# Prompt attention: block maxima of the selected branch first, the pick of blocks applied afterwards

### What does this kernel compute?

```python
s_c = jnp.einsum('bqgrd,bngd->bqgrn', qi, kc) * scale
m_c = (cmp_end[None, :] <= t[:, None])[None, :, None, None, :]
p_c = _masked_softmax(s_c, m_c, (-1,))
imp = jnp.sum(p_c, axis=3)          # then summed over the 2 compressed keys of each block
...
score = jnp.where(valid, imp + jnp.where(forced, FORCE_BONUS, 0.0), -FORCE_BONUS)
_, idx = lax.top_k(score, n_top)    # 8 of 16 blocks of 64 keys
...
p_s = _masked_softmax(s_s, m_s, (-2, -1))   # keys of the picked blocks, causal
p_w = _masked_softmax(s_w, m_w, (-1,))      # sliding window of 512
return gt[..., 0:1] * o_c + gt[..., 1:2] * o_s + gt[..., 2:3] * o_w
```

### Which lines change?

The rough maxima of the selected branch come before those of the window. They no longer have a mask added: VectorE takes a maximum for each block of 64 keys into `BM`, and when the pick is known, adds the pick's mask to the 16 block maxima of each head and takes the maximum of those. The causal edge of the last 128 keys is added on TensorE by one more product per head (identity times the causal table). The mask of 1024 columns (`SMASK`) and its causal add are gone. The pick (`select`) runs after the window's second maximum instead of before the first one of the selected branch. `conv_scale` runs after `rows` instead of after the window's last maximum. The compressed scores' product with the 0/1 mask is kept for the first tile alone. The compressed scores of the next phase come one unit earlier.

```diff
         def maxima(m):
-            return [("cmp", m)] + [(WINDOW, m, r) for r in range(R)] + [("turn", m)] + \
-                [(SELECTED, m, r) for r in range(R)] + [("rows", m)]
+            return [("cmp", m)] + [(SELECTED, m, r) for r in range(R)] + [("turn", m)] + \
+                [(WINDOW, m, r) for r in range(R)] + [("rows", m)]
...
-            todo = [("cmpv", m)] + (maxima(m + 1) if m + 1 < N_PH else [])
+            ahead = maxima(m + 1) if m + 1 < N_PH else []
+            todo = [("cmpv", m)] + ahead
             if m:
-                todo.insert(0, ("ov", m - 1, WINDOW))
-                todo.insert(2, ("ov", m - 1, SELECTED))
-                if m % G == 0:
-                    todo.insert(3, ("out", m // G - 1))
-                todo.insert(4 if m % G == 0 else 3, todo.pop(1))
+                outs = [("out", m // G - 1)] if m % G == 0 else []
+                todo = [("ov", m - 1, WINDOW)] + ahead[:1] + [("ov", m - 1, SELECTED)] + outs + [("cmpv", m)] + ahead[1:]
...
                 elif kind == "rows":
-                    pe.wait_ge(a_dve, taken((SELECTED, m, R - 1)))
+                    pe.wait_ge(p_mx, m + 1)
+                    pe.wait_ge(a_dve, taken((WINDOW, m, R - 1)))
...
+                        edge = kind == SELECTED and 4 * h + w // P > i
                         mm = pe.matmul(PS[:, b + h, 0:w], QQ[g][:, item[2], tile_q], KK[kind][g][:, at:at + w],
-                                       start=True, stop=True)
+                                       start=True, stop=not edge)
+                        if edge:
+                            mm = pe.matmul(PS[:, b + h, w - P:w], IDR[:, :], CAUSR[:, :], start=False, stop=True)
...
-                link(dve.tensor_tensor(sc, sc, cmm[:, None, :].to_broadcast([P, R, NB]), ALU.mult))
+                if i == 0:
+                    link(dve.tensor_tensor(sc, sc, cmm[:, None, :].to_broadcast([P, R, NB]), ALU.mult))
...
-                w = 2 * (i + 1)
                 link(dve.tensor_scalar(MX[:, :, 0:16], ST[:, None, 160:176].to_broadcast([P, R, 16]), BIG, None, ALU.mult))
-                link(dve.tensor_scalar(SMASK[:, 0:w * 64].rearrange("p (b t) -> p b t", t=64),
-                                       ST[:, 160:160 + w, None].to_broadcast([P, w, 64]), BIG, None, ALU.mult))
-                d = SMASK[:, i * P:(i + 1) * P]
-                link(dve.tensor_tensor(d, d, ATC[:, AC_CAUS:AC_CAUS + P], ALU.add))
+
+            def chosen_maximum(m):
+
+                w = 2 * (m // G + 1)
+                dve.wait_ge(a_dve, taken((SELECTED, m, R - 1)))
+                link(dve.tensor_tensor(BM[:, :, 0:w], BM[:, :, 0:w], MX[:, :, 0:w], ALU.add))
+                link(dve.tensor_reduce(ST[:, 180:184], BM[:, :, 0:w], AX.X, ALU.max))
+                dve.tensor_scalar(MX[:, :, 16 + SELECTED], ST[:, 180:184], -1.0, None, ALU.mult).then_inc(p_mx, 1)
...
-                msk = SMASK[:, 0:w] if kind == SELECTED else ATC[:, AC_WM + 640 - w:AC_WM + 640]
                 src = PS[:, b, 0:w] if w <= 512 else PS[:, b:b + 2, :].rearrange("p a t -> p (a t)")[:, 0:w]
+                if kind == SELECTED:
+                    dve.tensor_reduce(BM[:, r, 0:w // 64], src.rearrange("p (b t) -> p b t", t=64), AX.X, ALU.max).then_inc(a_dve, 1)
+                    return
+                msk = ATC[:, AC_WM + 640 - w:AC_WM + 640]
...
-                    if item[1:] == (m, 0) and kind == SELECTED:
+                    maximum(item)
+                    if kind == SELECTED and item[2] == 1:
+                        cmp_probs(m)
+                    elif kind == WINDOW and item[2] == 1:
                         select(m)
-                    maximum(item)
-                    if kind == WINDOW and item[2] == 1:
-                        cmp_probs(m)
-                    elif item[2] == R - 1:
-                        dve.wait_ge(a_dve, taken(item))
-                        if kind == WINDOW and m >= N_PH - NCH * CONV_STEPS:
-                            conv_scale(side)
-                            side += 1
+                        chosen_maximum(m)
+                elif kind == "rows" and m >= N_PH - NCH * CONV_STEPS:
+                    conv_scale(side)
+                    side += 1
```

More of the change, by code:

```diff
@@ L208, in build @@
     PTC = place("PTC", [P, P], F32, r_t + 4 * size(TP) + 256 + size(QT_N * 24) + 64 + 1024)
-    SMASK = scratch("SMASK", [P, 1024])
+    BM = scratch("BM", [P, R, 16])
     OC = scratch("OC", [P, R, G, HD])
@@ L213, in build @@
     assert a[0] <= r_t + 3 * size(TP), (a[0], r_t)
-    KR = place("KR", [P, 2, NB * (1 + SB)], F32, a[0] - size(288) - size(256) - size(512) - size(1024))
+    KR = place("KR", [P, 2, NB * (1 + SB)], F32, a[0] - size(288) - size(256) - size(512) - size(R, 16))
     f = [r_f]
@@ L323, in build @@
         a_full, a_dve, a_act = sem("a_full"), sem("a_dve"), sem("a_act")
+        p_mx = sem("p_mx")
         p_b, p_exp, p_v = sem("p_b"), sem("p_exp"), sem("p_v")
```

### What does the profiler show before the change?

How to read it: one execution, slowest core, us unless ns; L and a number is a source line. 1 busy time by engine, 2 the same in 40 slices (tenths; PEclk the granted TensorE clock), 3 DMA queues, 4 the chain that set the end, 5 groups by cost and what they waited for, 6 DMA issues and landing times. The chain is left out here.

```text
span 2999.9 us, 38692 instructions
## 1 busy us (share of the span) xinstructions
PE 2743.0 (91%) x15429; PEld 2524.5 (84%) x15429; DVE 1435.2 (48%) x2224; ACT 490.3 (16%) x710; POOL 713.0 (24%) x398
## 2 busy tenths in 40 slices
PE   8998766788988999999999999879999999999995
PEld 8998534445568999999999988879899999999983
DVE  4999145556634643333333337753643333333335
ACT  3121132223320310000000002130410000000003
POOL 3440120000012232322222322322232223322210
PEclk9997876999999999999999999989999999999998
DMA  4114820000021111111111111101011111111101
GB/s 156 57 36 151 199 99 1 0 1 1 1 102 36 36 43 42 42 42 48 42 42 42 42 35 29 49 29 43 29 47 44 42 42 42 42 44 47 42 7 60
DMA packets 79926, 145.01 MB, mean 48 GB/s; under 512 B 26398, under 2 KB 50206, under 8 KB 79390
## 3 DMA queue, kind: packets, MB, share of 16 engines
q1 hardware_dynamic: 55662, 125.49, 13.0%
q10 hardware_dynamic: 22640, 14.16, 1.6%
q0 software_dynamic: 1536, 4.20, 0.5%
HBM read 134.88 MB, written 13.07 MB: 49 GB/s over the span
## 5 line engine op out<-in xcount | busy, mean ns | idle before, releaser
L597 PE MATMUL PS<-XH,WH 128*128 128x364 f32 x3048 | 681.4, 332 | 50.5 <-DVE XL L1372 14.3
L544 POOL CAST WH<-RAW 128x1024 fp32r<-128x1024 f32 x177 | 208.6, 1179 | 1985.7 <-PE PS L597 1313.1
L597 PE MATMUL PS<-XL,WH 128*128 128x364 f32 x3048 | 677.5, 331 | 0.0
L597 PE MATMUL PS<-XH,WL 128*128 128x364 f32 x3048 | 677.3, 331 | 0.0
L597 PEld LDWEIGHTS PS<-XH,WH 128*128 128x128 f32 x3048 | 535.6, 190 | 52.8 <-issue 27.8
L597 PEld LDWEIGHTS PS<-XL,WH 128*128 128x128 f32 x3048 | 535.0, 190 | 0.0
L597 PEld LDWEIGHTS PS<-XH,WL 128*128 128x128 f32 x3048 | 534.3, 189 | 0.0
L546 POOL TENSOR_TENSOR WL<-RAW,WH 128x1024 fp32r<-128x1024 f32 x177 | 466.9, 2638 | 14.2
L578 PE MATMUL PS<-HH,WH 128*128 128x364 f32 x1056 | 354.1, 335 | 29.3 <-DVE Y L1825 15.1
L1825 DVE TENSOR_TENSOR Y<-Y,PS 128x364 f32<-128x364 f32 x480 | 254.1, 533 | 230.8 <-PE PS L583 225.8
L583 PE MATMUL PS<-HL,WH 128*128 128x364 f32 x1056 | 348.2, 330 | 0.0
(11 more groups left out here) (277 smaller groups left out, 2460.7 us busy)
## 6 DMA issues: line engine op xcount, KB each, us to landing
RAW<-wst SPq DMA_DIRECT2D x174, 512.0 KB, 3.3
XRAW<-xT SPq DMA_DIRECT2D x8, 546.0 KB, 10.6
Y<-xT SPq DMA_DIRECT2D x8, 546.0 KB, 7.0
yT<-Y ACTq DMA_DIRECT2D x3, 1456.0 KB, 9.7
PG<-cache SPq DMA_DIRECT2D x64, 64.0 KB, 2.2
PG<-cache ACTq DMA_DIRECT2D x64, 64.0 KB, 2.2
KVP<-cache POOLq DMA_DIRECT2D x32, 128.0 KB, 5.0
KVP<-cache SPq DMA_DIRECT2D x32, 128.0 KB, 3.7
```

Source lines behind the costliest of these rows:

```text
L544: pool.tensor_copy(WH[:, s, :], RAW[:, s, :]).then_inc(hi_done, 1)
L597: mm = pe.matmul(PS[:, 3 * bank_set + c, 0:CH], w, x[:, k, c * CH:(c + 1) * CH], start=(q == 0 and w is hi and x is XH), stop=(q == len(ks ...
```

### What were the times without the change?

| | |
|---|---|
| time, median of 3 runs | 3002.04 us (2997.66 to 3003.87) |
| span of the profiled execution | 2999.9 us |
| TensorE busy, of the span | 2743.0 us (91%) |
| VectorE busy, of the span | 1435.2 us (48%) |
| ScalarE busy, of the span | 490.3 us (16%) |
| stretch of prompt attention | about 466 to 854 us of the span |
| granted TensorE clock, 530 to 810 us | 0.92 to 1.00 of full |

### What did the forecast say?

TensorE's stream was taken to set the end of prompt attention, interrupted by VectorE. About 30 us gained less 10 for edge products gave 20 to 22 us off 3002: 2980 us, range 2960 to 2998.

### Did it help?

The edit saved 1.2% of the run time.

The changed kernel takes 2965.99 us (median of four runs, 2965.31 to 2968.00) against 3001.95 us before (2997.66 to 3003.87): ratio 0.9882, 95% interval 0.9869 to 0.9896, 36 us faster. The profiled executions have spans of 2999.9 and 2963.6 us.

The account below looks back on a forecast made before the run.

Parts of the forecast that it names:

- Some 30 us of TensorE's stops on VectorE go: Prompt attention: some 30 us of TensorE's waits for VectorE vanish, those at the transpose included, less a few us returning.
- a few us: Transpose of the maxima: the part of the removed stops that returns where it waits for the last window maximum.
- strongest rival: Transpose waits for pick, block sum, two window maxima; nothing gained, edge products cost up to 19 us: 3020 us; slower 0.06.
- 0.15 us for each edge product, 9.6 us, most of it exposed: TensorE's stream: 64 more products of 128 columns at 0.15 us each, 9.6 us added, mostly exposed.
- the bound of 0.29: VectorE: three small added operations a phase, at most 0.29 us each, 14 us at most over 16 phases.
- The block maxima cost what the masked maxima did: VectorE, selected branch: block maxima should cost about what the masked ones did.

### Why was the prediction right on the side and short on the size?

The forecast was 2980 us, 22 us off, with a range of 2960 to 2998; the time is 2965.99 us, 36 us off. The direction and the place were right and the sum was put together wrongly: two of its terms were too large, two gains were not in it. That the time still lay in the range is partly luck, since these errors offset each other. The part that the change is named after gains time by itself, and none once the two changes of order are there.

**Main cause.** In the nine late phases of the kernel before (those in which the convolution's scaling runs; the six ahead of them are called early), VectorE ran the convolution's scaling, the pick, the wide mask and the first selected maximum one after the other, and TensorE, whose two pairs of banks were full, waited for the end: 22.2 us at the rough score products, up to 3.4 us at a time. After one such stop, of 2.70 us, the timeline shows its products at half clock. With the scaling alone moved behind the transpose of the maxima, and all else as before, the kernel took 2975.9 us instead of 3002.3: 26 us. With the compressed scores of the next phase also put between the two transposes of outputs it took 2956.6 us: another 19 us. The rest of the change (block maxima, later pick, edge products) on top of these two gives the measured 2966.0 us: a loss of 9 us. So, added in this order, 26 + 19 - 9 = 36.

**The parts do not add in every order.** The block maxima and later pick alone, without either change of order, took 2980.4 us: they clear most of the same stop in another way (waits for maxima in the late phases 10.5 us instead of 24.7), because the pick no longer stands between the scaling and the products. With the compressed scores moved as well it took 2970.4 us, 10 less, and with the scaling behind the transpose too the 2966.0 us of the changed kernel, 4.4 less: 21 + 10 + 4 is the same gain, added in another order. Without the move of the compressed scores, moving the scaling gained nothing beside the block maxima (2984.8 against 2980.4 us, with overlapping runs). Either remedy clears most of the stop; both together clear it once.

**"Some 30 us of TensorE's stops on VectorE go": too much.** Over prompt attention the waits for VectorE's maxima at the score products and at the two transposes that follow them were 30.9 + 7.7 + 6.5 = 45.1 us. After the change they are 32.0 us (24.2 at the transpose of the maxima, 4.8 at that of the compressed probabilities, 1.6 + 1.4 at the score products). 13 us went, not 30. The prediction allowed "a few us" to return at the transpose; 24.2 - 6.5 = 17.7 us did, as its strongest rival (the stop only moves to the transpose) had it in part: the transpose now waits for pick, block sum and two window maxima in a row. The gain is one of the late phases, 24.7 to 9.6 us; in the early ones these waits rose from 17.0 to 19.5 us.

**The clock was left out.** The late phases of the kernel before ran at a granted clock of 0.96, and at 1.00 after. They last 243 us, so as an estimate this is worth 0.04 x 243, about 10 us. The kernel with the scaling alone moved shows it by itself: 769 matmul instructions in either case in the late phases, 208.3 us busy before and 199.5 with the move, 8.7 us less. The prediction counted a stop at its length only.

**The order of the compressed scores was left out.** The prediction did not price it at all. With the two output transposes next to each other, TensorE waited 11.6 us, in 14 stops, for ScalarE's copy of the second branch's output, and 0.3 us after the change. Putting that order back in the changed kernel alone cost 18.8 us (2984.8 us). Its profiled execution, the fastest of four, is 13.7 us longer than that of the changed kernel, and the stops of 12.0 us account for most of that. What the median has beyond it was not isolated. Beside the moved scaling the same order was worth 19 us, and beside the block maxima without it 10 us.

**"0.15 us for each edge product, 9.6 us, most of it exposed": mis-sized.** The price was taken from transposes of 128 columns. Without the edge products the kernel took 2967.1 us, no gain. Between one execution of each, the late phases are 2.7 us shorter without their 36 edge products, 0.075 each and half the price, and the early phases 1.4 us longer.

**What held.** Small operations of VectorE cost 0.17 to 0.20 us each, below the bound of 0.29. The block maxima cost what the masked maxima did (1.09 us over 896 columns, each; 45.8 us for 62 of them, 46.1 us for 64 before).

**Open.** Why the block maxima and later pick cost 9 us beside the two orders is only partly shown. Between the profiled executions with and without them, 3.1 us lie in the early and 3.6 us in the late phases. In the late ones TensorE is busy 1.9 us longer and idle 1.7 us longer, its waits for maxima being 9.6 us, all at the transpose, against 7.9; in the early ones these waits are 19.5 us against 17.6. Without the edge products the late phases' waits stay at about 11 us, so they come from the later pick or the order of the branches, which no run separated; the remaining difference of the medians was not isolated.

### What carries over to other kernels?

When an in-order engine waits at the end of a chain on another engine, first look whether something in that chain is needed by nobody waiting, and move it to where its engine has nothing to do: one moved block of 17 us of work gave 26 us, with no operation saved. Put a unit of independent work between two units of which the second needs a copy that starts only with the first; in this kernel that was worth 10 to 19 us, by what else was in place. Where two remedies clear the same stop, take each out of and put each into the kernel by itself: leaving the moved scaling out of the full change cost 4.4 us, which hides the 26 us that it gained alone. Before rewriting the computation of a chain, try the new order by itself: here the rewrite, on top of the two orders, cost 9 us.

### What did the runs show of the hardware that was not expected?

A stop of TensorE of 2.70 us cost more than its length: the next pair of 512-column value products took 1.91 us instead of 1.02 us, at the lower level of the clock, and the granted clock was 0.79 in the 8 us around it against 1.00 on either side. Leaving out 36 products of 128 columns, each behind a wide one, shortened the late phases by 2.7 us, 0.075 us each (3.9 us of busy time, of which 1.2 came back as idle time), half of the 0.15 us at which transposes of 128 columns follow each other.
